# A hybrid decoder trunk on eight cores: six convolution taps on TensorE, and the sample columns' taps on GpSimd

### What does this kernel compute?

```python
def odd_layer(x, buf, norm, w_in, b_in, conv_w, conv_b, ln_w, ln_b, w_out):
    h = rmsnorm(x, norm)
    p = h @ w_in + b_in
    u = p[..., :CONV_C] * jax.nn.sigmoid(p[..., CONV_C:2 * CONV_C])
    g = p[..., 2 * CONV_C:]
    ext = jnp.concatenate([buf.astype(u.dtype), u], axis=1)
    y = lax.conv_general_dilated(ext, conv_w[:, None, :].astype(u.dtype), (1,), 'VALID',
                                 dimension_numbers=('NWC', 'WIO', 'NWC'),
                                 feature_group_count=CONV_C) + conv_b
    y = jax.nn.silu(layernorm(y, ln_w, ln_b)) * jax.nn.silu(g)
    return x + y @ w_out, ext[:, -(CONV_W - 1):]
```

### What was edited?

PT goes from 5 to 6: TensorE takes six taps of every tile and VectorE 25. There are ten diagonal buffers, as before, for tiles that now need six each: ScalarE makes the first four diagonals of a tile ahead of its sigmoid and the last two behind it, when the diagonal matmuls of the tile before are done. The four products of the sample columns' taps with their weights, and the sum over the 31 taps, leave VectorE for GpSimd, which multiplies after the last tile's sample inputs are kept and then adds halves: 31 to 16, 8, 4, 2, 1. The names of semaphores change with it (left out here).

```diff
--- before.py
+++ after.py
@@ -50,7 +50,7 @@
 
 WB_T = 3
 
-PT = 5
+PT = 6
 RWID = RB * C
 CW = 31
 REACH = CW - 1
@@ -1713,7 +1713,7 @@
             c1 = ExitStack()
             with c1:
                 sb = own_sb(c1)
...
                 full = ("out_weights_loaded projection_ready pe_taps_ready gate_projection_ready mean_ready variance_ready out_ready final_square_sum_ready gate_sigmoid_done halo_masked sample_inputs_kept tap_diagonal_ready swish_gate_done squares_done "
                         "rstd_done swish_done glu_done gate_done tap_added taps_joined convolved sample_products_done sample_taps_done sample_convolved centred normalised affine_done swish_multiplied mixed_done "
                         "residual_added finished zeros_set inputs_normalised final_squares_summed sample_columns_summed").split()
@@ -1725,7 +1725,8 @@
                     for _ in range(n):
                         v, at = work_view(at, w)
                         group.append(v)
-                dgs = [sb(f"cdiag{i}", P, P) for i in range(2 * PT)]
+                DG, DEARLY = 2 * PT - 2, PT - 2
+                dgs = [sb(f"cdiag{i}", P, P) for i in range(DG)]
                 SQN = KT * OC
                 sq = early[:, 0:SQN].rearrange("p (k n) -> p k n", k=KT)
                 sg = [[sb(f"csg{i}", P, MC) for i in range(2)], [early[:, SQN + i * MC:SQN + i * MC + OC] for i in range(2)]]
@@ -1781,7 +1782,7 @@
                             for d in range(PT):
                                 pe.wait_ge(Z["a_dg"], PT * t + d + 1)
                                 a = HALO - REACH + DT + d
-                                mm = nc.tensor.matmul(TB[t % 2][:, 0:OWN], dgs[(PT * t + d) % (2 * PT)][:], U[t % 3][:, a:a + OWN], start=(d == 0), stop=(d == PT - 1))
+                                mm = nc.tensor.matmul(TB[t % 2][:, 0:OWN], dgs[(PT * t + d) % DG][:], U[t % 3][:, a:a + OWN], start=(d == 0), stop=(d == PT - 1))
                             mm.then_inc(Z["s_tap"], 1)
 
                         def mean(t):
@@ -1858,12 +1859,12 @@
 
                     @block.scalar
                     def _(act):
-                        def diagonals(t):
-
-                            if t >= 2:
-                                act.wait_ge(Z["s_tap"], t - 1)
-                            for d in range(PT):
-                                nc.scalar.activation(dgs[(PT * t + d) % (2 * PT)][:], ident, ACT.Copy, scale=cw[:, t, DT + d:DT + d + 1]).then_inc(Z["a_dg"], 1)
+                        def diagonals(t, late):
+
+                            if t > 1 - late:
+                                act.wait_ge(Z["s_tap"], t - 1 + late)
+                            for d in range(DEARLY, PT) if late else range(DEARLY):
+                                nc.scalar.activation(dgs[(PT * t + d) % DG][:], ident, ACT.Copy, scale=cw[:, t, DT + d:DT + d + 1]).then_inc(Z["a_dg"], 1)
 
                         def sample_inputs(t):
 
@@ -1872,7 +1873,9 @@
 
                         tables(act, SIGMOID_TANH)
                         for t in range(KT):
-                            diagonals(t)
+                            diagonals(t, 0)
+                            if t == 0:
+                                diagonals(t, 1)
                             act.wait_ge(Z["s_proj"], 2 * t + 2)
                             if t >= 2:
                                 act.wait_ge(Z["v_u"], t - 1)
@@ -1958,21 +1962,9 @@
                             dve.wait_ge(Z["s_tap"], t + 1)
                             nc.vector.tensor_tensor(Y[:, t, 0:OWN], TB[t % 2][:, 0:OWN], Y[:, t, 0:OWN], ALU.add).then_inc(Z["v_y"], 1)
 
-                        def sample_taps():
-
-                            dve.wait_ge(Z["a_us"], KT)
-                            for j in range(SL):
-                                ins = nc.vector.tensor_tensor(pr[:, :, j, :], Us[:, :, j:j + CW], cw[:], ALU.mult)
-                            ins.then_inc(Z["v_pr"], 1)
-
-                        def sample_sums():
-
-                            dve.wait_ge(Z["v_pr"], 1)
-                            nc.vector.tensor_reduce(sm[:], pr[:], AX, ALU.add).then_inc(Z["v_sm"], 1)
-
                         def sample_bias():
 
-                            dve.wait_ge(Z["v_sm"], 1)
+                            dve.wait_ge(Z["p_sm"], 1)
                             nc.vector.tensor_tensor(Y[:, :, OWN + 1:OC], sm[:], cpar[:, :, 3:4].to_broadcast([P, KT, SL]), ALU.add).then_inc(Z["v_ysm"], 1)
                             dve.wait_ge(Z["v_ysm"], 1)
                             nc.vector.tensor_reduce(ysum[:], Y[:, :, OWN:OC].rearrange("p t n -> p n t"), AX, ALU.add).then_inc(Z["v_yr"], 1)
@@ -1986,9 +1978,6 @@
                             nc.vector.scalar_tensor_tensor(H2[:, t, :], X2[:, t, :], cp["no"][:, t:t + 1], cp["rstd"][:], ALU.mult, ALU.mult).then_inc(Z["v_h"], 1)
                         glu(0)
                         for t in range(KT):
-                            if t == KT - 1:
-                                sample_taps()
-                                sample_sums()
                             taps(t)
                             if t == KT - 2:
                                 gate(0)
@@ -2043,6 +2032,21 @@
                     @block.gpsimd
                     def _(pool):
                         nc.gpsimd.memset(Y[:], 0.0).then_inc(Z["p_z"], 1)
+                        pool.wait_ge(Z["a_us"], KT)
+                        for j in range(SL):
+                            ins = nc.gpsimd.tensor_tensor(pr[:, :, j, :], Us[:, :, j:j + CW], cw[:], ALU.mult)
+                        ins.then_inc(Z["p_pr"], 1)
+                        half = CW // 2
+                        w, n = CW, 0
+                        while w > 1:
+                            half = w // 2
+                            pool.wait_ge(Z["p_pr"], n + 1)
+                            if w == 2:
+                                ins = nc.gpsimd.tensor_tensor(sm[:].unsqueeze(3), pr[:, :, :, 0:1], pr[:, :, :, 1:2], ALU.add)
+                            else:
+                                ins = nc.gpsimd.tensor_tensor(pr[:, :, :, 0:half], pr[:, :, :, 0:half], pr[:, :, :, w - half:w], ALU.add)
+                            w, n = w - half, n + 1
+                            ins.then_inc(Z["p_sm"] if w == 1 else Z["p_pr"], 1)
                 clear()
 
         gla_prefix_stage()
```

More of the change, by code:

```diff
@@ L1715, in conv_stage @@
                 sb = own_sb(c1)
-                names = ("d_wo s_proj s_tap s_gt s_mean s_var s_o s_fs a_sg a_live a_us a_dg a_sgt a_sq a_ln a_sw v_u v_g v_tap v_ys v_y v_pr v_sm v_ysm v_c v_n v_z v_gs v_m v_x v_f p_z v_h v_fa v_yr").split()
+                names = ("d_wo s_proj s_tap s_gt s_mean s_var s_o s_fs a_sg a_live a_us a_dg a_sgt a_sq a_ln a_sw v_u v_g v_tap v_ys v_y p_pr p_sm v_ysm v_c v_n v_z v_gs v_m v_x v_f p_z v_h v_fa v_yr").split()
                 full = ("out_weights_loaded projection_ready pe_taps_ready gate_projection_ready mean_ready variance_ready out_ready final_square_sum_ready gate_sigmoid_done halo_masked sample_inputs_kept tap_diagonal_ready swish_gate_done squares_done "
```

### What does the profiler show before the change?

One profiled execution on the slowest core, in us unless ns is written; L12 is line 12 of the kernel. 1 busy time (PEld: TensorE's weight loads), 2 busy tenths in 40 slices (PEclk: granted clock), 3 DMA queues, 4 the chain that ended last, 5 costly groups with the idle time before them and its releaser, 6 DMA issues. The chain is left out here.

```text
span 997.6 us, 20377 instructions; the slowest of 8 cores (991.4 to 997.6 us)
## 1 busy us (share of the span) xinstructions
PE 909.5 (91%) x8558; PEld 687.8 (69%) x8558; DVE 493.4 (49%) x1069; ACT 342.1 (34%) x719; POOL 263.6 (26%) x585
## 2 busy tenths in 40 slices
PE   4999999999599999999999997988987798999796
PEld 3555557877577777787787776666764576778585
DVE  1232351356437466574838457222225504799953
ACT  3344422455225352443525362231115212221141
POOL 0000000107555281836556281811700000000000
PEclk9999999999879999999999999997997998999898
DMA  8587910102121303022111324142007774000001
GB/s 251 174 234 215 274 37 0 43 12 64 26 71 23 76 2 74 24 35 65 22 34 23 97 86 98 43 106 76 13 18 223 253 281 169 2 3 3 5 1 44
DMA packets 88928, 82.32 MB, mean 83 GB/s; under 512 B 64610, under 2 KB 81028, under 8 KB 87172
## 3 DMA queue, kind: packets, MB, share of 16 engines
q1 hardware_dynamic: 86388, 72.09, 26.6%
q10 hardware_dynamic: 2448, 8.91, 3.0%
HBM read 74.41 MB, written 6.58 MB: 81 GB/s over the span
## 5 line engine op out<-in xcount | busy, mean ns | idle before, releaser
L1415 POOL TENSOR_TENSOR It<-IL,X 128x126 f32<-128x126 f32 (+22 forms) x279 | 113.9, 408 | 230.1 <-DMA IL<-tmp_LX 209.0
L782 PE MATMUL bank<-block_lora_state,projection_weights 128*128 128x257 f32 x576 | 137.6, 389 | 1.5 <-PEq L105 1.5
L1418 POOL TENSOR_TENSOR X<-X,It 128x126 f32<-128x126 f32 (+22 forms) x279 | 126.7, 454 | 21.9
L782 PEld LDWEIGHTS bank<-block_lora_state,projection_weights 128*128 128x128 f32 x576 | 106.9, 191 | 20.6 <-issue 4.5
L782 PE MATMUL bank<-odd_block,projection_weights 128*128 128x257 f32 x432 | 102.2, 386 | 3.3 <-DVE vx L1208 1.8
L782 PEld LDWEIGHTS bank<-odd_block,projection_weights 128*128 128x128 f32 x432 | 79.4, 189 | 17.8 <-DVE vx L1208 2.2
L1953 DVE SCALAR_TENSOR_TENSOR work<-work,ccw 128x256 f32<-128x256 f32 x192 | 77.4, 481 | 0.0
L821 PE MATMUL bank<-Hm,projection_weights 128*128 128x293 f32 (+1 forms) x272 | 75.2, 431 | 1.8 <-ACT work L1102 1.0
L1077 ACT ACTIVATE tmp<-bank,rpar 128x256 f32<-128x256 f32 x64 | 30.1, 470 | 136.0 <-PE bank L782 136.0
L298 PE MATMUL bank<-Wkg,xT 128*128 128x272 f32 x224 | 59.0, 420 | 10.7 <-DMA xT<-in_xp 10.7
L821 PEld LDWEIGHTS bank<-Hm,projection_weights 128*128 128x128 f32 (+1 forms) x272 | 50.7, 192 | 19.8 <-issue 5.4
(11 more groups left out here) (324 smaller groups left out, 1494.9 us busy)
## 6 DMA issues: line engine op xcount, KB each, us to landing
projection_weights<-in_w_gla ACTq DMA_DIRECT2D x17, 512.0 KB
Wc<-in_w_odd SPq DMA_DIRECT2D x5, 1536.0 KB, 19.8
xk<-in_xt SPq DMA_DIRECT2D x6, 1024.0 KB, 6.9
xT<-in_xp SPq DMA_DIRECT2D x6, 1024.0 KB, 11.2
projection_weights<-in_w_rk SPq DMA_DIRECT2D x1, 4608.0 KB, 29.7
IL<-tmp_LX SPq DMA_DIRECT2D x18, 256.0 KB, 4.3
projection_weights<-in_w_odd SPq DMA_DIRECT2D x1, 4608.0 KB, 29.8
block_lora_state<-in_xp SPq DMA_DIRECT2D x4, 1028.0 KB, 8.1
```

The source lines that it names most:

```text
L782: mm = nc.tensor.matmul(pj(j)[:, 0:nproj], W[:, j, k * P:(k + 1) * P], rhs[:, k, :], start=(k == 0), stop=(k == KT - 1))
L1415: nc.gpsimd.tensor_tensor(It[:, 0:mc, 0:w], IL[:, j:j + 1, j + 1:INV].to_broadcast([P, mc, w]), X2[:, 0:mc, j:j + 1].to_broadcast([P, mc, ...
L1418: nc.gpsimd.tensor_tensor(X2[:, 0:mc, j + 1:INV], X2[:, 0:mc, j + 1:INV], It[:, 0:mc, 0:w], ALU.add).then_inc(p_inv, 1)
```

### How fast was the old version?

| | before |
|---|---|
| time, median of 2 runs | 999.3 us (998.38 and 1000.21) |
| time of the profiled execution | 999.41 us |
| its span, slowest core (core 3) | 997.6 us; the cores 991.4 to 997.6 us |
| busy in the span: PE, DVE, ACT, POOL | 909.5, 493.4, 342.1, 263.6 us |
| conv stage, 880 to 912 us (32 us): PE, DVE, ACT, POOL busy | 32.00, 31.79, 7.55, 0.00 us |
| granted TensorE clock, 880 to 912 us | 1.00 |
| granted TensorE clock, 936 to 965 us | 0.82 |
| start of `glu` of two tiles in turn, chain of waits | 883.69 and 895.14 us |
| start of the mean matmul (L1790) behind the diagonal matmuls of 880.20 us | 882.36 us |
| GpSimd TENSOR_TENSOR, 128x126 f32, mean of one (L1415) | 408 ns |

### Faster or slower?

Change in run time: -0.5%.

The changed kernel takes 994.24 us (median of 21 runs) against 999.67 us for the kernel before (20 runs). The ratio is 0.995, with a 95% interval of 0.9936 to 0.9965: 5.0 us less, between 3.5 and 6.4 us. Single runs of either kernel differ by some microseconds, and within one run the cores reach the conv stage at different moments (in the profile after the first gated product starts between 828.6 and 839.6 us, in that of before between 831.9 and 841.6 us).

What follows compares the result with a forecast made beforehand. The prediction took VectorE to bound the conv stage (11.45 us a tile against TensorE's 10.51 us), with TensorE setting the end after the change; 3.9 + 1.9 + 0.6 = 6.4 us saved gave 993.0 us, range 990.8 to 996.6 us.

Steps and rivals of the forecast that it cites:

- an earlier sample mean: Conv stage's end: VectorE's sample sum 4.7 us sooner, TensorE free at 938.5 us and setting the end, 3.9 us sooner.
- a gate projection at the full clock: Behind the sample mean: the gate projection takes 3.7 us, not 5.56 us, a gain of 1.9 us.
- the mean matmuls: At the conv stage's end: the mean matmuls save about 0.6 us as the granted clock stays up.
- One tap from VectorE to TensorE: Conv tiles: VectorE loses 2.67 us over tiles 1 to 7; TensorE gains 3.4 us over eight; 0.43 us delay once.
- GpSimd's work "off the path": Sample products and adds on GpSimd: 6.5 us, may start near 917 us, wanted near 937 us; VectorE saves 2.45 us.
- The row behind the estimate: The profile page's figure for GpSimd, taken as 408 ns for 126 elements, giving the estimated 6.5 us.
- its rival: GpSimd holds VectorE up for all 6.5 us: sample sum near 944.3 us, kernel 1001 us; no separate chance given.
- TensorE as the one that sets the end: Conv stage's end: TensorE is free at 938.5 us, after VectorE's sample sum at about 937.8 us.
- The clock: Behind TensorE's wait: 7.34 us idle shrinks to nothing, clock stays up, saving 1.9 and 0.6 us; without it 995.4 us.

### Why was the prediction right, and where it missed?

- **The time.** 993.0 us were predicted, 994.2 us measured, inside the range. The gain of 6.4 us was to be 3.9 us by an earlier sample mean, 1.9 us by a gate projection at the full clock and 0.6 us by the mean matmuls. The first of these was 2.1 us. The mean of the eight cores behind the sample mean fell by 3.7 us and not by 2.5 us, but 1.3 us of that came from a faster output projection, which the prediction did not have and which isn't shown to be the change's. So the total lies as near to the forecast as it does partly by luck.

- **One tap from VectorE to TensorE: right.** A tap was priced at 0.381 us on VectorE and 0.43 us on TensorE, with 0.43 us lost once at the start. VectorE's pitch fell from 11.45 to 11.05 us, TensorE's rose from 10.52 to 10.93 us (six taps take 2.75 us, five 2.32 us). From the first to the last gated product core 0 took 74.58 us, not 76.11 us. These 1.5 us are what five taps less on VectorE and the one loss of 0.43 us come to. The loss is there too: in two kernels run on the same chip the third gated product came 17.99 us behind the first with five taps and 18.43 us with six.

- **GpSimd's work "off the path": the step that failed.** The prediction wanted GpSimd's products and additions early enough for them to cost nothing. Their size was nearly right: 6.5 us estimated, 7.2 us measured where no product was kept waiting (9.3 to 9.8 us for the products alone in the whole change, since the first waited). The row behind the estimate was misread: its 408 ns are a mean over 23 shapes, while the operations with 126 elements took 487 ns on that core, which would make 7.5 us, as 408 ns make 6.3 us. But GpSimd and VectorE held each other up. With six taps and the sample work left out, VectorE's sample sum began 20.91 us behind the last gated product; with it on GpSimd, 23.63 us; with it on VectorE, 23.44 us. What was taken off VectorE, 2.5 us, came back as 2.7 us of held instructions. With the move alone, at five taps, the stretch from the last gated product to the sample mean even grew from 24.5 to 25.4 us. The prediction had this as its rival, with the work costing VectorE all of its 6.5 us; it cost 2.7 us.

- **TensorE as the one that sets the end: wrong for that reason alone.** TensorE was to reach the sample mean after VectorE's sum. It waited 1.73 us for it instead, and the sample mean came 2.1 us sooner (100.61 to 98.48 us from the first gated product, core 0), not 3.9 us. With GpSimd's work left out it did not wait at all and came 0.9 us after VectorE, where 0.7 us was predicted. The sample mean then came 4.05 us sooner than in a five-tap kernel on the same chip (95.70 and 99.75 us from the first gated product), close to the 3.9 us of the sum.

- **The clock: right in kind and nearly in size, on a premise that did not hold.** The wait was to shrink to nothing, and 1.7 us of it stayed. Before, TensorE waited 7.3 us, and the granted clock fell from 2.4 to 1.2 GHz (1.00 to 0.50) in that wait; the gate projection behind it took 4.87 to 5.97 us. After, with a wait of 1.2 to 1.8 us, it took 3.68 us on seven of eight cores, but 5.37 us on core 0, the slowest of the profiled run; the mean matmuls gave 0.67 us. Together that is 2.2 us in the mean of the eight cores, and 2.4 us with the clock up on all of them; 2.5 us were forecast. That the wait was the cause is shown by filling it: the old kernel with 14 matmuls that nobody reads in it, and nothing else changed, had the gate projection at 3.68 us on all eight cores and, timed on another chip, a ratio of 0.9976 (0.9952 to 0.9999).

**The main cause.** Of the 5 us, 4.3 us are shown to come from the tap that moved from VectorE to TensorE, in two ways: VectorE's chain ends about 2.1 us sooner, and TensorE's wait shrinks so far (7.3 to 1.7 us) that its clock stays up behind it on seven of eight cores, worth about 2.2 us. The samples' move to GpSimd gives nothing: with the taps alone the sample mean came 23.7 us after the last gated product, with the whole change 23.9 us. The time of the kernel with the taps alone, a ratio of 0.9968 (0.9938 to 0.9998) to the kernel before, is too wide to tell it from the whole change's 0.995.

**Left open.** The mean from the sample mean to the end fell by 3.7 us, more than 2.2 us, mainly because before the output projection took 30.9 to 31.0 us on cores 4 to 7, and 28.33 us in the profile after, 1.3 us in the mean of the eight cores. In a second profile with the taps alone it again took 31.1 to 31.9 us on those four cores, behind a wait of at most 1.55 us. So this part isn't shown to be the change's. The late diagonals were not tried by themselves; TensorE shows no wait for them, and its pitch grew by no more than the sixth tap.

### What carries over to other kernels?

An idle engine isn't free help where its instructions hold up those of the busy one: here 2.5 us of work taken off VectorE cost it 2.7 us. Ask for each stretch which of the two would wait, and price the move by what GpSimd's instructions hold up, not by when the result is wanted. Where a chain of VectorE bounds TensorE, a small shift of work counts twice if it makes a wait of TensorE short enough for the clock to stay up; a wait that can't be removed can be filled with matmuls nobody reads, as here 14 of them brought the gate projection back to 3.68 us. A short stretch within a stage can repeat to a few hundredths of a us from core to core (24.48 to 24.51 us from the last gated product to the sample mean before), where twenty runs of each kernel leave its gain open by 1.4 us either way.

### What was not expected of the hardware?

- GpSimd's instructions and VectorE's instructions on SBUF held each other up, and either can be the one that waits. A GpSimd product of 0.7 us took 7.69 us behind VectorE's back-to-back taps; VectorE's 0.48 us taps took up to 1.50 us beside an addition of 1.22 us. In the kernel with the move alone the products got through at once (3.43 us for four) and VectorE lost 3.4 us. What decides who goes first wasn't tried, and whether the two exclude each other altogether isn't shown. The two instructions of VectorE with an input in PSUM that ran beside the later products were not held (0.42 and 0.48 us, as elsewhere). The Trainium skill says in GPSIMD Engine Reference, section 8, Key points, that GpSimd shares its SBUF interfaces with VectorE and contends with its instructions that have two SBUF inputs or run in a 2-port mode. By that rule, the trace agrees for the taps and the joining sum, which have two SBUF inputs; for the two TENSOR_SCALAR rows it shows the delay (0.53 and 0.76 us for 0.41 and 0.35 us) but not their mode.

- A wait of 1.2 to 1.8 us left the clock up on seven cores; on core 0, with 1.73 us, it fell only when the wait was over. The granted clock in stretches of 1 us, core 0 after (columns: busy us and counts of PE, PEld, DVE, ACT and POOL, then the clock, the DMA share and GB/s):

```profile
938.00:939.00 1.00, 0.90 (x5) 0.84 (x6) 0.84 (x3) 0.46 (x2) 0.00 (x0) 1.00 0.00 0
939.00:940.00 1.00, 1.00 (x6) 0.77 (x5) 0.95 (x3) 0.51 (x3) 0.00 (x0) 0.74 0.00 0
940.00:941.00 1.00, 1.00 (x4) 0.81 (x3) 1.00 (x4) 1.00 (x4) 0.00 (x0) 0.50 0.00 0
...
942.00:943.00 1.00, 1.00 (x4) 0.78 (x4) 0.63 (x2) 0.69 (x3) 0.00 (x0) 0.56 0.00 0
943.00:944.00 1.00, 1.00 (x6) 0.87 (x5) 0.00 (x0) 0.00 (x0) 0.00 (x0) 1.00 0.00 0
```

Six other cores waited as long (1.72 to 1.76 us) and had no such fall, so these traces don't show what decides it; core 0 was the slowest core of that profile, by 0.4 us.
